# Second half of the attention gate computed between the attention's items

### Which function is being tuned?

```python
def diff_attend(q, k, v, lam):
    s = jnp.einsum('bqhmd,bkhmd->bhmqk', q, k, preferred_element_type=jnp.float32) * ATTN_SCALE
    p = jax.nn.softmax(s, axis=-1)
    a = p[:, :, 0] - lam * p[:, :, 1]
    o = jnp.einsum('bhqk,bkhe->bqhe', a.astype(v.dtype), v, preferred_element_type=jnp.float32)
    return o.astype(v.dtype)

def merge_branches(h, o, f, lam_init, g_subln, w_attn_out, w_four_out, w_gate, b_gate, w_out):
    o = rmsnorm(o, g_subln) * (1.0 - lam_init)
    y_attn = o.reshape(*o.shape[:-2], V_WIDTH) @ w_attn_out
    y_four = fourier_mix(f) @ w_four_out
    gates = jax.nn.sigmoid((h @ w_gate + b_gate).astype(jnp.float32)).astype(h.dtype)
    g_attn, g_four = gates[..., :D_MODEL], gates[..., D_MODEL:]
    return (g_attn * y_attn + g_four * y_four) @ w_out
```

### What does the change do?

GA 1 is no step of its own any more. Its 32 units (a block of 128 output channels and a block of 128 inputs, three products each) run within the attention's loop, after the turning of the probabilities of item j - 2 and before the product with the values: one unit per item in layer 0, two in layer 1. They accumulate in PSUM bank 5, so the turned probabilities have bank 4 alone, where they had banks 4 and 5. ScalarE copies each finished block to SBUF, and applies the Sigmoid to the four blocks after the attention. The split of WA's first four chunks, whose slots GA 1 now holds until its last block, moves from GA 1 to the loop's last iterations. As the normalised activations H must stay until GA 1 is done, the attention's result is written over the queries (QK), and the split results change regions: the turned result goes to H's region, the merged one to that of the queries. The squares of the per-head norm go to another scratch with two slots for four.

```diff
@@ regions @@
-    O = view("o_tok", [P, 4, HEADS, P], F32, rH)
-    OThi = view("ot_hi", [P, KT, T], F32R, rQ)
-    OTlo = view("ot_lo", [P, KT, T], F32R, rQ + 16 * KB)
-    sq = view("sq", [P, 2, T], F32, rQ)
+    OThi = view("ot_hi", [P, KT, T], F32R, rH)
+    OTlo = view("ot_lo", [P, KT, T], F32R, rH + 16 * KB)
+    Mhi = view("m_hi", [P, KT, T], F32R, rQ)
+    Mlo = view("m_lo", [P, KT, T], F32R, rQ + 16 * KB)
+    sq = view("sq", [P, 2, T], F32, rH + 16 * KB)
+    m_free = view("m_free", [P, 2, T], F32, rQ)
@@ plan @@
+    GATE_UNITS = 4 * KT
+    def gate_units(i, j):
+        per = GATE_UNITS // len(items[i])
+        return range(per * j, per * (j + 1))
+    def split_at(i):
+        per = GATE_UNITS // len(items[i])
+        return {(3 * KT + CK * ch + CK - 1) // per + 2: place_of[i][(("WA", 0), ch)] for ch in range(4)}
@@ TensorE, attention @@
-            wait_all_emptied(pe, (i, "GA", 1, 3))
+            wait_all_emptied(pe, (i, "GA", 0, 3))
+            def late_gate(u):
+                ct, kt = u // KT, u % KT
+                n = place_of[i][(("GA", 1), kt // CK)]
+                if ct == 0 and kt % CK == 0:
+                    pe.wait_ge(lo_ready, n + 1)
+                if kt == 0 and ct:
+                    pe.wait_ge(g_out, 8 * i + ct)
+                wcol, c0 = slice(ct * P, (ct + 1) * P), col0[i]
+                m = product(pe, ps[:, 5, c0:T], whi(n)[:, kt % CK, wcol], wlo(n)[:, kt % CK, wcol],
+                            Hhi[:, kt, c0:T], Hlo[:, kt, c0:T], kt == 0, kt == KT - 1)
+                if ct == 3 and kt % CK == CK - 1:
+                    m.then_inc(w_used, 1)
+                elif kt == KT - 1:
+                    m.then_inc(g_sum, 1)
...
                     pe.wait_ge(a_comb, f + t + 1)
-                    if t >= 2:
-                        pe.wait_ge(a_trc, f + t - 1)
+                    if t >= 1:
+                        pe.wait_ge(a_trc, f + t)
                     for k in range(keys(q) // P):
-                        m = pe.transpose(ps[:, 4 + t % 2, k * P:(k + 1) * P], A[:, t % 2, k * P:(k + 1) * P], ident)
+                        m = pe.transpose(ps[:, 4, k * P:(k + 1) * P], A[:, t % 2, k * P:(k + 1) * P], ident)
                     m.then_inc(a_tr, 1)
                 if j < len(its):
                     ada_fill(2 * j + 1, 2 * j + 2)
+                    for u in gate_units(i, j):
+                        late_gate(u)
@@ ScalarE, attention @@
+                if j >= 1 and j - 1 in gate_ends:
+                    ct = gate_ends[j - 1]
+                    if ct < 3:
+                        act.wait_ge(g_sum, 3 * i + ct + 1)
+                    else:
+                        act.wait_ge(w_used, place_of[i][(("GA", 1), 3)] + 1)
+                    act.activation(GA[:, 4 + ct, col0[i]:T], ps[:, 5, col0[i]:T], ACT.Copy).then_inc(g_out, 1)
...
+                if j in split_at(i):
+                    split_hi(act, split_at(i)[j])
...
-                    if t >= 4:
-                        act.wait_ge(o_ss[i], t - 3)
-                    act.activation(osq[:, t % 4, :], O[:, q, h, :], ACT.Square, accum_out=oss[:, c:c + 1]).then_inc(o_ss[i], 1)
+                    if t >= 2:
+                        act.wait_ge(o_ss[i], t - 1)
+                    act.activation(wrs[:, 4 * (t % 2):4 * (t % 2) + 4, :, :].rearrange("p k s e -> p (k s e)"),
+                                   QK[:, h, q * P:(q + 1) * P], ACT.Square, accum_out=oss[:, c:c + 1]).then_inc(o_ss[i], 1)
@@ ScalarE, steps @@
                     attention(i)
+                    act.wait_ge(g_out, 8 * i + 4)
+                    for t in range(4, KT):
+                        act.activation(GA[:, t, col0[i]:T], GA[:, t, col0[i]:T], ACT.Sigmoid,
+                                       bias=vec[i][:, V_BG + t:V_BG + t + 1]).then_inc(g_out, 1)
...
-                if n < exp0[i]:
+                if n < exp0[i] and not in_attention(i, n):
                     split_hi(act, n)
@@ VectorE, attention @@
-                    dve.tensor_scalar(O[:, q, h, :], ps[:, 6, 0:P], arec[:, t % 4, 0:1], None,
+                    dve.tensor_scalar(QK[:, h, q * P:(q + 1) * P], ps[:, 6, 0:P], arec[:, t % 4, 0:1], None,
                                       ALU.mult).then_inc(a_oc, 1)
+                if j in split_at(i):
+                    split_lo(dve, split_at(i)[j])
...
-                if n < exp0[i]:
+                if n < exp0[i] and not in_attention(i, n):
                     split_lo(dve, n)
```

More of the change, by code:

```diff
@@ L241, in build @@
     FT = view("f_feat", [P, FG, T], F32, rV)
-    osq = view("o_sq", [P, 4, P], F32, rH + 16 * KB)
     ot32 = view("ot32", [P, 2, T], F32, rV)
@@ L262, in build @@
     ada_row = [view("ada_row_h", [P, AC], F32, rH + 30 * KB), view("ada_row_v", [P, AC], F32, rV + 8 * KB)]
-    ada_row.append(ada_row[0])
+    ada_row.append(ada_row[1])
     xT32 = view("xT32", [P, KT, P], F32, rG)
@@ L403, in build @@
     lam_in, lam_s, lam_e = sem("lam_in"), sem("lam_s"), sem("lam_e")
+    g_sum, g_out = sem("g_sum"), sem("g_out")
     a_s, a_neg, a_exp, a_comb, a_tr, a_trc, a_pv, a_oc = (
@@ L511, in build, with in_attention @@
     place_of = [{sc: mix0[i] + n for n, sc in enumerate(stream_of(i))} for i in range(DEPTH)]
+    GATE_UNITS = 4 * KT
[5 more added lines that the diff above has]
+        return {(3 * KT + CK * ch + CK - 1) // per + 2: place_of[i][(("WA", 0), ch)] for ch in range(4)}
+    def in_attention(i, n):
+        return place_of[i][(("WA", 0), 0)] <= n <= place_of[i][(("WA", 0), 3)]
     ADA_TURN = {("V", 0): 1, ("WA", 1): 2}
@@ L555, in build @@
                     add_tile((i, "OT", h), "act")
-            for t in range(8 if s[0] == "WF" else 4):
+            for t in range(0 if s == ("GA", 1) else 8 if s[0] == "WF" else 4):
                 add_tile((i, s[0], s[1], t), "dve" if s[0] in ("WF", "WA", "WO") else "act")
@@ L686, in build, with square_of @@
     wide_before = lambda e: sum(g_ > 2 for g_ in GROUPS[:e])
+    def square_of(i, k, a, b):
+        return m_free[:, k % 2, a - SEQ:b - SEQ] if i else sq[:, k % 2, a:b]
     def spread(ap, shape):
@@ L1046, in token_sums @@
                     tc = slice(g * SEQ, (g + 1) * SEQ)
-                    pe.matmul(acc[32 * g:32 * g + 32, 0:SEQ], ones[:, 0:32], sq[:, k % 2, tc],
+                    pe.matmul(acc[32 * g:32 * g + 32, 0:SEQ], ones[:, 0:32], square_of(i, k, tc.start, tc.stop),
                               start=k == 0, stop=k == KT - 1, skip_group_check=True)
@@ L1154, in attention @@
                 for q in tiles[i]:
-                    m = pe.transpose(bank((i, "OT", h))[:, q * P:(q + 1) * P], O[:, q, h, :], ident)
+                    m = pe.transpose(bank((i, "OT", h))[:, q * P:(q + 1) * P], QK[:, h, q * P:(q + 1) * P], ident)
                 m.then_inc(tile_done, 1)
@@ L1197, in _ @@
                     by_tokens(n, ch, [(i, "V", s[1], t) for t in range(4)])
+                elif s == ("GA", 1):
+                    continue
                 elif kind == "WA":
@@ L1206, in _ @@
                         pe.wait_ge(m_l, KT * i + CK * (ch + 1))
-                    by_weights(n, ch, [(i, "WO", s[1], t) for t in range(4)], c0, (Hhi, Hlo), 4)
+                    by_weights(n, ch, [(i, "WO", s[1], t) for t in range(4)], c0, (Mhi, Mlo), 4)
                 else:
@@ L1526, in norm_squares @@
                     act.wait_ge(n_squ, (KT - 1) * o + k - 1)
-                act.activation(sq[:, k % 2, c0:T], X[:, k, c0:T], ACT.Square).then_inc(n_sq, 1)
+                act.activation(square_of(1 if c0 else 0, k, c0, T), X[:, k, c0:T], ACT.Square).then_inc(n_sq, 1)
         def norm_apply(name, c0, scale, bias, split):
@@ L1578, in empty_step @@
             c0, kind = col0[i], s[0]
-            if kind in ("WF", "WO"):
+            if kind in ("WF", "WO") or s == ("GA", 1):
                 return
@@ L1585, in empty_step @@
                     act.wait_ge(m_f, KT * i + b + 1)
-                    act.activation(Hhi[:, b, c0:T], G[:, b, c0:T], ACT.Copy).then_inc(m_h, 1)
+                    act.activation(Mhi[:, b, c0:T], G[:, b, c0:T], ACT.Copy).then_inc(m_h, 1)
                     continue
@@ L1609, in attention @@
             its = items[i]
+            gate_ends = {(KT * (ct + 1) - 1) // (GATE_UNITS // len(its)): ct for ct in range(4)}
             for j in range(len(its) + 4):
@@ L1627, in attention @@
                         act.wait_ge(a_pv, first_item[i] + t - 1)
-                    act.activation(AT[:, b, 0:keys(q)], ps[:, 4 + b, 0:keys(q)], ACT.Copy).then_inc(a_trc, 1)
+                    act.activation(AT[:, b, 0:keys(q)], ps[:, 4, 0:keys(q)], ACT.Copy).then_inc(a_trc, 1)
+                if j in split_at(i):
+                    split_hi(act, split_at(i)[j])
                 t = j - 4
@@ L1927, in empty_step @@
             elif kind == "WA":
+                if s[1]:
+                    dve.wait_ge(g_out, 8 * i + 8)
                 for t in range(4):
@@ L1937, in empty_step @@
```

(4 more changed lines are left out.)

### What does the profiler show before the change?

One profiled execution on the slowest core, in us unless ns is written; L12 is line 12 of the kernel. 1 busy time (PEld: TensorE's weight loads), 2 busy tenths in 40 slices (PEclk: granted clock), 3 DMA queues, 4 the chain that ended last, 5 costly groups with the idle time before them and its releaser, 6 DMA issues. The chain is left out here.

```text
span 1467.6 us, 26899 instructions
## 1 busy us (share of the span) xinstructions
PE 1362.5 (93%) x11330; PEld 980.3 (67%) x11330; DVE 565.7 (39%) x1157; ACT 456.5 (31%) x898; POOL 174.9 (12%) x222
## 2 busy tenths in 40 slices
PE   4899999999998995999999988999998897999995
PEld 2778778885556873666666647998895695655652
DVE  2412354424775626411111126385438655111113
ACT  3622122334665315000100125562347633000001
POOL 5300110001330000022122120000000000000001
PEclk8899999999998997999999988999999998999998
DMA  9873564325881252979999992364240268999996
GB/s 369 340 296 127 203 244 158 100 88 190 258 255 72 87 215 104 362 262 359 397 401 403 408 387 88 112 193 135 93 144 29 87 229 327 418 418 419 418 418 266
DMA packets 116380, 362.47 MB, mean 247 GB/s; under 512 B 13197, under 2 KB 13538, under 8 KB 115618
## 3 DMA queue, kind: packets, MB, share of 16 engines
q1 hardware_dynamic: 91232, 272.82, 49.6%
q0 software_dynamic: 24272, 85.76, 16.2%
q10 hardware_dynamic: 754, 2.15, 0.4%
HBM read 339.03 MB, written 27.00 MB: 249 GB/s over the span
## 5 line engine op out<-in xcount | busy, mean ns | idle before, releaser
L668 DVE TENSOR_TENSOR w_lo<-w_raw,w_hi 128x1024 fp32r<-128x1024 f32 x128 | 155.5, 1224 | 307.0 <-ACT w_hi L664 306.8
L672 PE MATMUL ps<-h_hi,w_hi 128*128 128x512 f32 (+1 forms) x704 | 247.7, 352 | 12.5 <-DVE h_lo L1854 6.9
L673 PE MATMUL ps<-h_lo,w_hi 128*128 128x512 f32 (+1 forms) x704 | 245.6, 349 | 0.0
L674 PE MATMUL ps<-h_hi,w_lo 128*128 128x512 f32 (+1 forms) x704 | 245.4, 349 | 0.0
L664 ACT ACTIVATE w_hi<-w_raw 128x1024 fp32r<-128x1024 f32 x128 | 134.7, 1058 | 299.7 <-PE ps L674 286.7
L672 PEld LDWEIGHTS ps<-h_hi,w_hi 128*128 128x128 f32 x704 | 135.3, 192 | 33.0 <-DVE h_lo L1854 7.3
L674 PEld LDWEIGHTS ps<-h_hi,w_lo 128*128 128x128 f32 x704 | 135.2, 192 | 16.7
L673 PEld LDWEIGHTS ps<-h_lo,w_hi 128*128 128x128 f32 x704 | 135.3, 192 | 16.3
L1304 PE MATMUL ps<-ring,xT 128*32 128x256 f32 x2336 | 131.5, 384 | 1.3 <-ACT xT L1753 1.3
L1304 PEld LDWEIGHTS ps<-ring,xT 128*32 128x32 f32 x2336 | 78.0, 111 | 51.0 <-issue 3.4
L642 POOL DMA_DIRECT2D w_raw<-in_w_ada x84 | 60.8, 725 | 332.2 <-PE ps L960 327.8
(11 more groups left out here) (344 smaller groups left out, 2080.7 us busy)
## 6 DMA issues: line engine op xcount, KB each, us to landing
ring<-in_w_e_up SPq DMA_DIRECT2D x90, 512.0 KB, 13.9
w_raw<-in_w_ada POOLq DMA_DIRECT2D x84, 512.0 KB, 5.5
ring<-in_w_e_gate SPq DMA_DIRECT2D x80, 512.0 KB, 13.6
ring<-in_w_e_down SPq DMA_DIRECT2D x60, 512.0 KB, 15.1
ring_h<-in_w_e_down SPq DMA_DIRECT2D x58, 512.0 KB, 15.2
w_raw<-in_w_in SPq DMA_DIRECT2D x56, 512.0 KB, 3.6
w_raw<-in_w_gate SPq DMA_DIRECT2D x32, 512.0 KB, 5.5
ring_h<-in_w_e_gate SPq DMA_DIRECT2D x28, 512.0 KB, 13.6
```

Of the source, the lines that this page charges most:

```text
L668: dve.tensor_tensor(wlo(n), raw[:, slot(n), :, :], whi(n).bitcast(F32), ALU.subtract).then_inc(lo_ready, 1)
L672: pe.matmul(acc, sh, mh, start=first, stop=False, skip_group_check=True)
L673: pe.matmul(acc, sh, ml, start=False, stop=False, skip_group_check=True)
L674: return pe.matmul(acc, sl, mh, start=False, stop=last, skip_group_check=True)
```

### What were the times without the change?

| | |
|---|---|
| time, median of 3 runs | 1468.86 us (1464.8 to 1469.65) |
| the profiled execution's own time | 1469.43 us |
| its span in the profile | 1467.6 us |
| TensorE busy | 1362.5 us (93%) |
| VectorE busy | 565.7 us (39%) |
| ScalarE busy | 456.5 us (31%) |
| mean granted TensorE clock | 0.962 |
| one high half of a weight split, ScalarE | 1058 ns |
| one low half of a weight split, VectorE | 1224 ns |
| GA 1 of layer 0, 96 products, TensorE busy | 21.67 us in 326 to 348 us |
| attention's loop, layer 0 | about 348 to 447 us |
| attention's loop, layer 1 | about 1101 to 1153 us |

### What happened to the run time?

Change in run time: +0.36%.

The changed kernel took 1473.22 us (median of 12 runs, 1468.51 to 1480.01) against 1468.74 us (12 runs, 1464.8 to 1471.32) for the kernel before: ratio 1.0036, 95% interval 1.0023 to 1.0048. It is slower, by 4.5 us by the medians. The profiled execution of the changed kernel took 1476.79 us, more than its median, so the traces (1475.0 against 1467.6 us of span) differ by 7.4 us, 2.9 us more than the medians do. So a difference under 1 us in layer 0 says little. Layer 1's loop took 50.05 us in three traces, and the stretch between the layers 627.4 to 628.8 us in four.

What follows compares the result with a forecast made beforehand. TensorE was taken to bound the kernel, in layer 1 as much through its chain with VectorE and ScalarE. Gains of 3.0 and 2.9 us against costs of 1.2, 5.0 and 2.6 gave +2.9 us: 1471 us, 1462 to 1480.

Steps and rivals of the forecast that it cites:

- its sum: Whole kernel: -3.0 - 2.9 + 1.2 + 5.0 + 2.6 = +2.9 us, rounded down a little to 1471 us.
- The splits' price: Loops' last iterations and end: four weight splits per layer moved there cost 2 us in layer 0, 3 us in layer 1.
- Layer 1's loop: Attention loop, layer 1: one bank makes items 3.43 us each, costing 8.0 of the stage's 10.9 us; 2.9 us stay gained.
- the ramp: Start of layer 0's loop: two gate units run while the first softmax is computed, filling about 1.4 us.
- waits on the gate's bank: Three waits for the one PSUM bank of the gate, costing about 1.2 us.
- Layer 0's loop: Attention loop, layer 0: gate products of 21.7 us move in and fill only ramp and some load waits, together 3 us.
- waits on the adaLN weights: Layer 0's loop: gate products fill some waits on these weights' loads, together with the ramp 3 us.
- The Sqrt table: Second norm, both layers: the late Sigmoid displaces this table, and its reload costs 1.28 us per layer, 2.6 us in all.
- The strongest way to a faster kernel: Gate hides fully beneath layer 1's chain, splits cost nothing: with the ramp 1458 us; chance of faster by over 0.3% 0.22.

### Why was the prediction right on the whole, and where it was wrong?

The forecast was 1471 us, 1462 to 1480, with a chance of 0.45 for no difference over 0.3% and of 0.33 for slower by more. 1473.22 us were measured, a ratio of 1.0036 (1.0023 to 1.0048). The sign of its sum, +2.9 us, was right. That the number came so near was in part luck, as errors cancelled: in the traces layer 0 gained 0.1 us where 3.0 were forecast, layer 1's loop 4.1 us where 1.7 were (2.9 less 1.2), the loops' ends cost 10.0 us where 5.0 were, and the table load nothing where 2.6 were.

**The main cause.** The change lost its time because the four splits of the output projection's weights per layer, made ahead of the loop before, were made in the attention loop's last iterations. There each (1.06 us on ScalarE, 1.22 us on VectorE) stands in program order ahead of the last items' softmax, on which all waits, and the first of them opens a gap of 3.28 us in TensorE in layer 1 (1.42 us with splits of 16 columns), after which TensorE's granted clock falls from 1.00 to 0.50 earlier than before. From the last scores to the first turning of the result it took 16.08 and 17.63 us where it had taken 11.99 and 11.71 us. With the splits alone moved so in the kernel before, the kernel took 1480.05 us, ratio 1.0082 (1.0053 to 1.0111). With three of the four made after the turned result, the changed kernel took 1470.66 us and came back to ratio 1.0001 (0.9988 to 1.0015).

**The splits' price, mis-sized.** The forecast had 5 us (2 and 3). Reducing them to 16 of 512 columns brought the two ends to 14.37 and 12.75 us, so they cost 1.7 and 4.9 us there, 6.6 us, of which the 1.7 is uncertain by 0.9, since layer 0's end took 16.08 and 15.16 us in two traces of the same code. A further 0.9 us stood in layer 0's loop, where one item took 5.00 us for 4.15. What the forecast left out was the clock: a group of eight products with the values took 1.89 to 2.04 us at half clock where it had taken 1.13 to 1.16 us.

**The ends beyond the splits, missed.** 3.4 of the 10.0 us remained with the small splits, 2.4 in layer 0 and 1.0 in layer 1. The gate's last products, 0.7 us per layer, fall behind the last scores. In layer 0, with the small splits, the last item's probabilities were ready 1.58 us before they were turned: the one bank was still to be copied, and on ScalarE a table load (1.28 us) and the gate's last copy (0.58 us) stood ahead of that copy. In the kernel before the same table load delayed no turning, since the other bank was free. With one bank in the kernel before layer 0's end grew by 0.46 us; one group of products at half clock (1.91 us for 1.16) adds 0.75 us. An estimate from these rows, 0.7 + 0.46 + 0.58 + 0.75, is 2.5 us for layer 0's 2.4; no run took these parts away one by one, so this split is argued, not shown.

**Layer 1's loop, right.** The forecast was that a turning now waits for the copy before it, and 3.43 us per item; 3.45 us were measured, with such waits of 0.16 to 0.34 us after the ramp. Its price in the loop is shown: with two banks again in layer 1 the items came 3.26 us apart and the loop took 48.02 us for 50.05, and the kernel 1471.1 us, ratio 1.0020 (1.0009 to 1.0031). The forecast kept 2.9 us in layer 1 less 1.2 us for waits on the gate's bank. The traces show 11.24 us gone and 7.11 us come, 4.1 us; the loop's figure lacks the gate's last products, 0.7 us, which run at the end. The 1.2 us had nothing to stand for: in the changed kernel TensorE waited nowhere in the two loops for the gate's copy.

**Layer 0's loop, wrong in size.** 3 us were to be gained, 1.4 of them at the ramp and the others from waits on the adaLN weights. 21.56 us left and 21.47 us came back, 0.1 us. The ramp did fill: its wait of 1.41 us is gone. The waits on the adaLN weights were hardly there: 0.27 and 0.20 us in the whole loop of the kernel before. Against it stand the item that a split made 0.9 us longer, and the one bank. In the kernel before one bank made this loop 5.0 us longer. With the gate between most of that hid, and four items took 2.84 us more for 2.73 us of products.

**The Sqrt table, wrong.** 2.6 us were forecast for reloading it in the second norm. The load is there (1.28 us), but at 534.30 us, more than 25 us before the Sqrt that needs it, in a stage in which ScalarE otherwise waits for TensorE; the Sqrt of layer 0 waited 1.82 us for TensorE, as before (1.83 us). The forecast overlooked that the kernel before already has a small Sqrt at that point, made only to bring the table in early. The Trainium skill, "ScalarE activation tables: per-element evaluation and per-set limits", section "What a function is on this engine", has two functions of different sets one load of 1283 ns apart; the trace agrees with the price, and that price reached no end here. This error of 2.6 us covered half of what the ends had been given too little, which was luck.

**The strongest way to a faster kernel**, by the forecast, was the gate hidden under layer 1's chain with the splits free. The gate did not hide fully (3.45 us per item for 2.86), yet with three splits moved behind the turned result and two banks in layer 1 the kernel took 1465.6 us, ratio 0.9977 (0.9967 to 0.9986): what separated the change from a gain was the place of the splits and one PSUM bank.

### What carries over to other kernels?

Work that is moved into a loop drags its preparation along: ask where the next stage's operands are then made, and keep that out of the last iterations, where every engine's queue is part of one chain; behind the loop, under the next stage's first products, the same splits cost nothing that could be seen. A loop that alternates buffers has a price per buffer even where its engine looks full; count in which order the chain passes producer, copy and next producer before giving one away. And a gap of TensorE at the end of a stage is priced with the work that follows it at half clock, not by its own length.

### What did the runs show of the hardware?

The granted clock fell from 1.00 to 0.50 after different lengths of idling: in the changed kernel behind single waits of 2.65 us (layer 0) and 3.28 us (layer 1), among shorter ones. With the same wait of 3.28 us in layer 1 but three splits fewer after it, it was down only for part of the next 4 us (0.57 in 1151 to 1155 us) and at 1.00 in 1155 to 1159 us; with waits of 1.42 and 1.16 us (splits of 16 columns, layer 1) it stayed at 1.00. In layer 0 of that run it was at 0.80 and 0.77 in 444 to 452 us, around a single wait of 1.82 us. Windows of the run with three splits moved:

```profile
1151.00:1155.00 4.00, 3.63 (x21) 3.36 (x20) 0.61 (x2) 3.01 (x8) 0.00 (x0) 0.57 0.01 2
1155.00:1159.00 4.00, 1.58 (x13) 1.23 (x11) 1.35 (x5) 1.33 (x7) 0.56 (x1) 1.00 0.00 0
```

In the changed kernel the clock was at 0.52 on average over 449 to 469 us and 1150 to 1171 us (0.68 over 449 to 465 us and 0.74 over 1152 to 1165 us before). A table load also cost no more than its own time: it began at 1151.63 us, and the next activation at 1152.92 us.
